# Weight tiles of odd number issued by GpSimd on the software DMA queue, in an encoder layer on eight cores

## The chip, the cores and the metric

The kernel runs on the 8 cores of one Trainium2 chip. Every core executes the same program on its own 32 of the 256 tokens; the cores exchange nothing. The metric is the device time in microseconds (us) of the slowest core.

## What is computed

One encoder layer: an embedding norm, a mixer of 12 dilated and 4 differential attention heads, and a feed-forward part that picks 16 single-neuron experts for each of 8 heads by product keys. Cut to what matters:

```python
h = layer_norm(x)                                   # (256, 2048)
qa, ka, va, qd, kd, vd = split(h @ w_in)            # w_in 2048 x 6144
mixed = concat(head_rms(dilated(qa, ka, va)), head_rms(differential(qd, kd, vd)))
h = layer_norm(ALPHA * h + mixed @ w_out)           # w_out 2048 x 2048
s = einsum('thcd,hcnd->thcn', h @ w_query, sub_keys)
idx, g = top 16 of the sums of the two top-16 lists of s, softmax
y = sum_k g_k * gelu(peer_u[idx_k] . h) * peer_v[idx_k]
out = layer_norm(ALPHA * h + y)
```

All data is float32.

## The kernel before

**Weights.** They come as 80 tiles of 128 partitions x 2048 numbers (1 MiB each, 8 KB for a partition), in the order in which they are used. Tiles 0 to 7 alternate between the part of the key weights that is rotated (`w_k_rot`, even) and the query weights of head group 0 (`w_q`, odd). Tiles 8 to 31 hold the other key weights (`w_k`, three for each of four head groups) and the query weights of groups 1 to 3 (four each). Tiles 32 to 47 are `w_v` (`V0` = 32), 48 to 63 `w_out` (`O0` = 48), 64 to 79 `w_query` (`E0` = 64). `load` (L326) issues the DMA of one tile into slot `tile % 16` of a ring of `SLOTS` = 16 slots in SBUF. Before the slot's next tile is issued, `wait_used` (L345) waits on `w_used` (for the first even tiles on `k_used`), which TensorE raises when it has read a tile. `wait_tile` (L341) is TensorE's wait for a tile.

**Queues.** All 80 tiles are issued by SP (L455 to L458) on its hardware queue, called q1 in the profile, in the order of their numbers; the queue of each DMA is served in that order. Ahead of them SP issues x in two halves of 1 MiB (L453), and between tiles 63 and 64 the 1 MiB of product keys, `keysT` (L461). ScalarE issues the small inputs on a queue of its own (q10, L499 to L503): the rows of the embedding norm, the constants, gains and lambdas. GpSimd (POOL) issues the 64 expert gathers of 1 MiB each (L481 to L494) on the software queue, q0: 32 of `peer_u`, 32 of `peer_v`, into 19 slots `rows`, of which 3 lie over the dead `hT` and 16 over the ring.

**The stages on TensorE.** The gain and bias rows of the embedding norm are spread (L992); VectorE takes the statistics of x in two halves (L654), GpSimd the power -1/2 of the variance (L473), VectorE norms h in eight pairs of columns (L666, L673), TensorE turns each pair (L1017) and ScalarE copies it to `hT`. For each pair TensorE then multiplies the queries of group 0 (L1037, odd tiles) and the rotated keys (L1027, even tiles). The query weights are carried through the key weights (L1105), turned (L984) and multiplied with `hT` to scores (L1138), batch by batch, with the softmax on VectorE and ScalarE. The value stage alternates `weigh_tokens` (L1204) and `values` (L1230): each of the 16 value steps ends the use of one `w_v` tile and so frees a slot for a `w_out` tile. Then come the head norm (GpSimd's second pow, L478), the output projection (L978 on `w_out`), the first wide norm (GpSimd's third pow, L480), the expert queries of two units (L1306 on `w_query`, 8 tiles for each unit) with key scores (L1324), and VectorE's top-k (L894 to L939). A unit's 16 row numbers release 16 gathers of `peer_u` (`pick_ready`). VectorE multiplies each gathered tile with the token rows (L962), and TensorE sums the `peer_v` rows (L978 again, on `rows`).

**What sets GpSimd's order.** It is written out: two fills, the first pow behind `emb_var`, two fills, the second pow behind `o_eps`, the third behind `wide_var`, then the gathers. GpSimd executes in that order, so that each wait holds back all that follows.

Of the kernel before, what the change touches and what calls it, by code (L numbers as in the profile page):

```python
# [83 lines left out]
O0, E0 = V0 + TILES, V0 + 2 * TILES  # L84
Z_AHEAD = 3
SLOTS = 16
# [77 lines left out]
def encoder_layer(nc, x, emb_gb, constants, w_k_rot, w_k, w_q, w_v, w_out, w_query, head_gain, lambdas, ln_gains,  # L164
# [110 lines left out]
    ALL_TILES = E0 + TILES  # L275
# [50 lines left out]
    def load(eng, tile):  # L326
        if tile < FRONT:
            i, j = divmod(tile, 2)
            source = w_k_rot[i] if j == 0 else w_q[i]
        elif tile < V0:  # L330
            g, j = divmod(tile - Q0, GROUP)
            source = w_q[g * QUERY_TILES + j] if j < QUERY_TILES else w_k[g * KEY_TILES + j - QUERY_TILES]
        else:
            source = next(array[tile - first] for array, first in (
                (w_query, E0), (w_out, O0), (w_v, V0)) if tile >= first)
        return eng.dma_start(slot(tile)[:], source).then_inc(w_in[tile % SLOTS], 16)

    def slot(tile):
        return ring[tile % SLOTS]
# [5 lines left out]
    def wait_used(eng, tile):  # L345

        i, j = divmod(tile, 2)
        if tile < FRONT and j == 0:
            eng.wait_ge(k_used, (i + 1) * (KT // ROT_TILES))
        elif tile < FRONT:  # L350
            eng.wait_ge(w_used, i + 1)
        else:
            eng.wait_ge(w_used, tile - ROT_TILES + 1)
# [94 lines left out]
    with nc.Block() as block:  # L448

        @block.sync  # L450
        def _(sp):
            x_v = x.rearrange("(t p) d -> p t d", p=P)
            for t in range(T):  # L453
                sp.dma_start(h[:, t, :], x_v[:, t, :]).then_inc(x_in[t], 16)
            for tile in range(ALL_TILES):  # L455
                if tile >= SLOTS:
                    wait_used(sp, tile - SLOTS)
                load(sp, tile)  # L458
                if tile == O0 - 1 + SLOTS:

                    sp.dma_start(keysT[:], keys_t).then_inc(keys_in, 16)  # L461
            sp.wait_ge(final_done, 1)
            sp.dma_start(out, final[:]).then_inc(stored, 16)
            sp.wait_ge(stored, 16)


        @block.gpsimd
        def _(pool):
            nc.gpsimd.memset(one_row[:], 1.0).then_inc(fills, 1)
            nc.gpsimd.memset(mhalf[:], -0.5).then_inc(fills, 1)  # L470
            pool.wait_ge(fills, 2)
            pool.wait_ge(emb_var, 1)
            nc.gpsimd.tensor_tensor(rstd[:, :, 1], rstd[:, :, 0], mhalf[:, 0:T], ALU.pow).then_inc(emb_root, 1)  # L473

            for zeros in (q_rest, q_rot):
                nc.gpsimd.memset(zeros[:], 0.0).then_inc(map_zeros, 1)
            pool.wait_ge(o_eps, 1)
            nc.gpsimd.tensor_tensor(rms[:, 1, :], rms[:, 0, :], mhalf[:, 0:PER], ALU.pow).then_inc(o_root, 1)  # L478
            pool.wait_ge(wide_var, 1)
            nc.gpsimd.tensor_tensor(rstd[:, 0, 1:2], rstd[:, 0, 0:1], mhalf[:, 0:1], ALU.pow).then_inc(wide_root, 1)  # L480
            for g in range(2 * PICKS):  # L481
                k = g % PICKS
                if g < PICKS and k % TOPK == 0:
                    pool.wait_ge(pick_ready, k // TOPK + 1)
                last = g - ROW_SLOTS
                if FREE_SLOTS <= g < ROW_SLOTS:
                    wait_used(pool, LAST_TILES + g - FREE_SLOTS)
                if 0 <= last < PICKS:
                    pool.wait_ge(dotted, last + 1)
                elif last >= PICKS:  # L490
                    pool.wait_ge(row_used, last - PICKS + 1)
                nc.gpsimd.indirect_dma_start(  # L492
                    rows[g % ROW_SLOTS][:], None, peer_u if g < PICKS else peer_v,
                    bass.IndirectOffsetOnAxis(pick_row[:, k:k + 1], 0)).then_inc(row_in[g % ROW_SLOTS], 16)  # L494
# [909 lines left out]
```

## Time and profile before

| | us |
|---|---|
| median of three runs | 478.39 (477.94 to 478.57) |
| the profiled execution, its own time | 478.08 |
| its span (core 6, the slowest) | 476.2 |
| spans of cores 0 to 7 | 475.7, 472.5, 475.6, 474.0, 475.8, 472.0, 476.2, 471.0 |

Mean granted TensorE clock of the cores: 0.742 to 0.752. In the profile PE is TensorE's matmuls, PEld its weight loads, DVE VectorE, ACT ScalarE, POOL GpSimd, SP the sync engine; SPq, POOLq and ACTq are the queues on which an engine issues DMAs. The DMA share is the mean busy share of the core's 16 DMA engines, and GB/s what they moved. "To landing" is the time from the issue of a DMA to its full semaphore. Times are us from the start of the span.

### The profile page before, as it was taken

What the parts mean: (1) busy time and instruction counts of PE and PEld (TensorE: products, weight loads), DVE (VectorE), ACT (ScalarE), POOL (GpSimd) and SP (SyncE); (2) the same over time, 40 slices, a digit from 0 to 9 for tenths busy, and PEclk for the clock granted to TensorE, in tenths of its full rate; (3) what the DMA queues carried; (4) which work ended last, traced back from release to release, by engine and by line L of the source; (5) the groups of instructions that cost most, each with busy time, mean ns of one, the idle gap of its engine ahead of it and who ended that gap; (6) DMA issues with size and microseconds to landing.
All of it is one profiled execution on the core that took longest, in us unless ns stands there. A gap on an engine that the chain in (4) does not pass through costs nothing.

```text
span 476.2 us, 5982 instructions; the slowest of 8 cores (471.0 to 476.2 us)
## 1 busy us (share of the span) xinstructions
PE 307.2 (65%) x2618; PEld 130.4 (27%) x2618; DVE 158.5 (33%) x323; ACT 45.2 (9%) x110; POOL 93.6 (20%) x75
## 2 busy tenths in 40 slices
PE   5699999999999999989685331000000465656663
PEld 1244435655658555522232010000000000000000
DVE  2822055313132111120206019999996200000002
ACT  1201112111221100030010011000000100000000
POOL 0100000000000000000002722888886222200000
PEclk9999999999999999968788555555555555555556
DMA  7999999999999899999999999999999999999991
GB/s 222 268 345 345 341 348 332 349 317 343 331 341 348 303 319 337 340 347 343 346 343 338 321 332 348 341 345 338 343 334 323 349 331 338 343 347 344 337 353 54
DMA packets 21807, 155.53 MB, mean 327 GB/s; under 512 B 2434, under 2 KB 2690, under 8 KB 2962
## 3 DMA queue, kind: packets, MB, share of 16 engines
q1 hardware_dynamic: 12096, 87.30, 54.4%
q0 software_dynamic: 9216, 67.11, 41.2%
q10 hardware_dynamic: 468, 0.72, 0.8%
q8 instruction: 21, 0.34, 0.3%
q14 instruction: 6, 0.05, 0.0%
HBM read 154.86 MB, written 0.26 MB: 326 GB/s over the span
## 4 chain that ended last, share of the span: by engine, by line
PE 42%; DMA 15%; another core or an unknown queue 12%; POOL 9%; DVE 4%; issue 2%; ACT 2%; ACTq 0%; SPq 0%
PE bank L978 12%; DMA rows<-peer_v,pick_row 10%; POOL rows L492 9%; PE bank L1138 7%; PE bank L1204 6%; DMA ring<-w_query 5%; PE bank L1105 5%; PE bank L1230 3%; PE bank L1037 3%; PE bank L984 2%; PE bank L1249 1%; PE bank L1145 0%; ACT qw L544 0%; PE bank L1292 0%
## 5 line engine op out<-in xcount | busy, mean ns | idle before, releaser
L978 PE MATMUL bank<-rows,spread_coef 128*32 128x512 f32 x256 | 61.9, 1060 | 110.5 <-DMA rows<-peer_v,pick_row 110.5
L962 DVE CUSTOM_DVE_ANT_0 rows<-rows,x_rep 128x2048 f32<-128x2048 f32 x32 | 71.3, 2287 | 4.4 <-DMA rows<-peer_u,pick_row 4.3
L492 POOL DMA_INDIRECT rows<-peer_v,pick_row x32 | 46.5, 1454 | 39.2 <-PE bank L978 27.7
L492 POOL DMA_INDIRECT rows<-peer_u,pick_row x32 | 43.9, 1370 | 49.9 <-DVE pick_row L937 40.7
L978 PEld LDWEIGHTS bank<-rows,spread_coef 128*32 128x32 f32 x256 | 6.5, 141 | 165.8 <-DMA rows<-peer_v,pick_row 165.8
L867 DVE BATCH_NORM_STATS2 wide_stats<-bank 128x6 f32<-128x512 f32 x2 | 1.4, 699 | 120.8 <-PE bank L978 120.8
L478 POOL TENSOR_TENSOR rms<-rms,mhalf 128x4 f32<-128x4 f32 x1 | 1.0, 1013 | 187.0 <-DVE rms L859 187.0
L1306 PE MATMUL bank<-ring,h1T 128*32 128x256 f32 x256 | 22.1, 503 | 16.0 <-DMA ring<-w_query 12.8
L1027 PE MATMUL bank<-ring,hT 128*128 128x512 f32 x64 | 32.0, 647 | 0.0
L1204 PE MATMUL bank<-probsT,h 128*128 128x512 f32 (+2 forms) x76 | 31.6, 545 | 0.0
L1138 PE MATMUL bank<-hT,qwT_even 128*128 128x256 f32 x96 | 25.8, 393 | 0.0
L1105 PE MATMUL bank<-ring,qT_rest 32*32 32x512 f32 x416 | 22.1, 600 | 1.2 <-ACT qT_rest L532 0.7
L1037 PE MATMUL bank<-ring,hT 128*32 128x128 f32 x512 | 18.6, 281 | 3.6 <-DMA ring<-w_q 2.2
L1138 PEld LDWEIGHTS bank<-hT,qwT_even 128*128 128x128 f32 x96 | 16.5, 190 | 7.1 <-issue 4.1
L852 DVE COPY zT<-bank 128x512 f32<-128x512 f32 x8 | 5.5, 692 | 38.4 <-PE bank L1204 38.4
L1138 PE MATMUL bank<-hT,qwT_odd 128*128 128x256 f32 x64 | 18.2, 397 | 0.0
L978 PE MATMUL bank<-ring,mixT 128*32 128x512 f32 x128 | 17.4, 711 | 0.0
L1230 PE MATMUL bank<-ring,zT 128*32 128x128 f32 x512 | 17.2, 275 | 0.3 <-ACT zT L603 0.3
L1306 PEld LDWEIGHTS bank<-ring,h1T 128*32 128x32 f32 x256 | 9.4, 139 | 28.0 <-DMA ring<-w_query 16.5
L992 PE MATMUL bank<-emb_row,one_row 1*128 1x512 f32 x16 | 13.2, 970 | 5.9 <-DMA emb_row<-emb_gb 5.9
L1027 PEld LDWEIGHTS bank<-ring,hT 128*128 128x128 f32 x64 | 12.4, 205 | 14.8 <-issue 14.8
L1230 PEld LDWEIGHTS bank<-ring,zT 128*32 128x32 f32 x512 | 13.1, 109 | 10.6 <-issue 10.3
(168 smaller groups left out, 255.6 us busy)
## 6 DMA issues: line engine op xcount, KB each, us to landing
ring<-w_q SPq DMA_DIRECT2D x16, 1024.0 KB, 27.9
ring<-w_v SPq DMA_DIRECT2D x16, 1024.0 KB, 24.8
ring<-w_out SPq DMA_DIRECT2D x16, 1024.0 KB, 9.4
ring<-w_query SPq DMA_DIRECT2D x16, 1024.0 KB, 19.6
ring<-w_k SPq DMA_DIRECT2D x12, 1024.0 KB, 32.7
ring<-w_k_rot SPq DMA_DIRECT2D x4, 1024.0 KB, 25.0
h<-x SPq DMA_DIRECT2D x2, 1024.0 KB, 9.4
keysT<-keys_t SPq DMA_DIRECT2D x1, 1024.0 KB, 12.9
```

Source lines behind the costliest of these rows:

```text
L492: nc.gpsimd.indirect_dma_start(rows[g % ROW_SLOTS][:], None, peer_u if g < PICKS else peer_v, bass.IndirectOffsetOnAxis(pick_row[:, k:k + ...
L962: nc.vector.tensor_tensor_reduce(u_rows[:], u_rows[:], x_rep[:], 1.0, 0.0, ALU.mult, ALU.add, pre[:, k:k + 1]).then_inc(dotted, 1)
L978: ins = nc.tensor.matmul(out_bank[n * OWN:(n + 1) * OWN, :], stationary, tile[:, n * W:(n + 1) * W], start=start, stop=stop)
L984: ins = nc.tensor.transpose(out_bank[:, i * P:(i + 1) * P], src[:, i * P:(i + 1) * P], ident)
L992: nc.tensor.matmul(bank[in_bank][:], one_row[:], emb_rows[part][:, q * 512:(q + 1) * 512], start=True, stop=True).then_inc(mark, 1)
L1027: ins = nc.tensor.matmul(bank[b][:], hT[:, kt, t * P:(t + 1) * P], rot_weights(kt), start=(kt == 0), stop=(kt == KT - 1))
L1037: ins = nc.tensor.matmul(query_bank(g)[n * OWN:(n + 1) * OWN, 0:DH], hT[:, kt, 0:OWN], slot(query_tile(g, kt))[:, c:c + DH], start=(kt == ...
L1105: ins = nc.tensor.matmul(bank[QW_BANKS[c]][n * OWN:(n + 1) * OWN, :], qT_rest[rows_r, b, n * OWN:(n + 1) * OWN], slot(key_tile(b, tile_of( ...
L1138: nc.tensor.matmul(score_bank(b), qwT(b)[:, kt, :], hT[:, kt, :], start=(kt == 0), stop=False)
L1204: ins = nc.tensor.matmul(z_bank(d)[:, columns], h[:, k, d * P:(d + 1) * P], probsT[:, k, columns], start=(k == 0), stop=(k == T - 1))
L1230: ins = nc.tensor.matmul(bank[b][n * OWN:(n + 1) * OWN, 0:DH], zT[:, kt, i * P + n * OWN:i * P + (n + 1) * OWN], slot(V0 + kt)[:, c:c + DH ...
L1306: ins = nc.tensor.matmul(bank[QUERY_BANK[u]][n * OWN:(n + 1) * OWN, 0:2 * P], h1T[:, i, n_of * OWN:(n_of + 1) * OWN], slot(tile)[:, c:c + ...
```

## The change

SP issues tiles 0, 2, ..., 78 only, and `keysT` behind tile 62 in place of 63. GpSimd issues the 40 odd tiles on the software queue with the same `load` and the same wait for the slot, in three stretches: tiles 1 and 3 ahead of its wait for `emb_var`; tiles 5 to 61 behind the two fills and ahead of its wait for `o_eps`; tiles 63 to 79 behind the second pow and ahead of the wait for `wide_var`. Bytes, slots, semaphores and their counts, and what the other engines do stay as they are.

```diff
--- before.py
+++ after.py
@@ -452,11 +452,11 @@
             x_v = x.rearrange("(t p) d -> p t d", p=P)
             for t in range(T):
                 sp.dma_start(h[:, t, :], x_v[:, t, :]).then_inc(x_in[t], 16)
-            for tile in range(ALL_TILES):
+            for tile in range(0, ALL_TILES, 2):
                 if tile >= SLOTS:
                     wait_used(sp, tile - SLOTS)
                 load(sp, tile)
-                if tile == O0 - 1 + SLOTS:
+                if tile == O0 - 2 + SLOTS:
 
                     sp.dma_start(keysT[:], keys_t).then_inc(keys_in, 16)
             sp.wait_ge(final_done, 1)
@@ -468,14 +468,24 @@
         def _(pool):
             nc.gpsimd.memset(one_row[:], 1.0).then_inc(fills, 1)
             nc.gpsimd.memset(mhalf[:], -0.5).then_inc(fills, 1)
+
+            def odd_tiles(first, last):
+                for tile in range(first, last, 2):
+                    if tile >= SLOTS:
+                        wait_used(pool, tile - SLOTS)
+                    load(pool, tile)
+
+            odd_tiles(1, 5)
             pool.wait_ge(fills, 2)
             pool.wait_ge(emb_var, 1)
             nc.gpsimd.tensor_tensor(rstd[:, :, 1], rstd[:, :, 0], mhalf[:, 0:T], ALU.pow).then_inc(emb_root, 1)
 
             for zeros in (q_rest, q_rot):
                 nc.gpsimd.memset(zeros[:], 0.0).then_inc(map_zeros, 1)
+            odd_tiles(5, E0 - 1)
             pool.wait_ge(o_eps, 1)
             nc.gpsimd.tensor_tensor(rms[:, 1, :], rms[:, 0, :], mhalf[:, 0:PER], ALU.pow).then_inc(o_root, 1)
+            odd_tiles(E0 - 1, ALL_TILES)
             pool.wait_ge(wide_var, 1)
             nc.gpsimd.tensor_tensor(rstd[:, 0, 1:2], rstd[:, 0, 0:1], mhalf[:, 0:1], ALU.pow).then_inc(wide_root, 1)
             for g in range(2 * PICKS):
```

GpSimd at the start of the program, before (`fills`, `emb_var`: the semaphores of its own fills and of VectorE's variances; ring_77 is slot 1, ring_79 slot 3, `rstd` and `q_rest`, `q_rot` the targets of the pow and of the fills):

```order
L469 MEMSET one_row 1x128
L470 MEMSET mhalf 128x4
L473 ISA
L473 TENSOR_TENSOR rstd<-rstd,mhalf 128x2 [waits emb_var,fills]
L476 MEMSET q_rest 128x256
L476 MEMSET q_rot 128x256
L478 TENSOR_TENSOR rms<-rms,mhalf 128x4 [waits o_eps]
```

and with the change:

```order
L469 MEMSET one_row 1x128
L470 MEMSET mhalf 128x4
L336 DMA ring_77<-w_q 128x2048
L336 DMA ring_79<-w_q 128x2048
L481 ISA
L481 TENSOR_TENSOR rstd<-rstd,mhalf 128x2 [waits emb_var,fills]
L484 MEMSET q_rest 128x256
L484 MEMSET q_rot 128x256
L336 DMA ring_81<-w_q 128x2048
L336 DMA ring_83<-w_q 128x2048
L336 DMA ring_85<-w_k 128x2048
```

Two issues now stand ahead of the wait for `emb_var`, and the odd tiles from 5 on stand behind the pow and the fills that follow that wait.

GpSimd around its second pow, with the change (ring_89 is slot 13 for tile 61, ring_91 slot 15 for tile 63, ring_77 slot 1 for tile 65; before, only the third pow stood behind the second, and the gathers behind that):

```order
L336 DMA ring_89<-w_out 128x2048 [waits w_used]
L487 TENSOR_TENSOR rms<-rms,mhalf 128x4 [waits o_eps]
L336 DMA ring_91<-w_out 128x2048 [waits w_used]
L336 DMA ring_77<-w_query 128x2048 [waits w_used]
L336 DMA ring_79<-w_query 128x2048 [waits w_used]
```

The second pow now stands between tiles 61 and 63; six more odd tiles (69 to 79) follow these rows, then the third pow with its wait for `wide_var`, then the gathers.

SP around `keysT`, before (ring_90, ring_91: slots of tiles 62 and 63; ring_76 that of tile 64):

```order
L336 DMA ring_90<-w_out 128x2048 [waits w_used]
L336 DMA ring_91<-w_out 128x2048 [waits w_used]
L461 DMA keysT<-keys_t 128x2048
L336 DMA ring_76<-w_query 128x2048 [waits w_used]
L336 DMA ring_77<-w_query 128x2048 [waits w_used]
L336 DMA ring_78<-w_query 128x2048 [waits w_used]
```

and with the change:

```order
L336 DMA ring_90<-w_out 128x2048 [waits w_used]
L461 DMA keysT<-keys_t 128x2048
L336 DMA ring_76<-w_query 128x2048 [waits w_used]
L336 DMA ring_78<-w_query 128x2048 [waits w_used]
L336 DMA ring_80<-w_query 128x2048 [waits w_used]
```

`keysT` stays in SP's queue, now between tiles 62 and 64 and with the even tiles alone around it.

## Rows read from the trace of the kernel before

**Rows 1.** The page: busy share of the DMA engines in 40 slices.
```profile
DMA  7999999999999899999999999999999999999991
```

**Rows 2.** Windows, core 6: stretch, busy time of five engines, PEclk, DMA share, GB/s.
```profile
264.00:272.00 8.00, 2.49 (x24) 0.60 (x16) 0.00 (x0) 0.00 (x0) 6.15 (x7) 0.50 0.99 323
30.00:160.00 130.00, 125.59 (x1284) 72.48 (x1284) 40.77 (x123) 23.12 (x61) 0.00 (x0) 1.00 1.00 339
...
163.00:166.00 3.00, 3.00 (x43) 2.01 (x40) 0.00 (x0) 0.59 (x1) 0.00 (x0) 1.00 0.72 193
```

**Rows 3.** Windows of cores 3 and 7, columns as above.
```profile
264.00:272.00 8.00, 3.13 (x32) 1.01 (x32) 0.00 (x0) 0.28 (x1) 6.11 (x8) 0.59 0.99 357
...
163.00:166.00 3.00, 3.00 (x41) 1.56 (x37) 0.00 (x0) 0.59 (x1) 0.00 (x0) 1.00 1.02 415
```

**Rows 4.** Timeline, core 6: start, duration, engine, line, work [idle before, releaser].
```profile
13.15 2.47 DVE L654 BATCH_NORM_STATS2 emb_stats<-h 128x6 f32<-128x512 f32 x4 [2.66 <-DMA h<-x]
...
19.88 1.08 PE L1017 MATMUL bank<-cst,h 128*128 128x128 f32 x4 [0.61 <-DVE h L673]
...
23.15 1.08 PE L1037 MATMUL bank<-ring,hT 128*32 128x128 f32 x16 [2.19 <-DMA ring<-w_q]
...
24.16 1.22 PE L1027 MATMUL bank<-ring,hT 128*128 128x512 f32 x1
```

**Rows 5.** Core 6: SP's issues at 1.66 and 3.53: size, us to landing.
```profile
ring<-w_k_rot SPq DMA_DIRECT2D x1, 1024.0 KB, 14.4
...
ring<-w_k_rot SPq DMA_DIRECT2D x1, 1024.0 KB, 22.9
```

**Rows 6.** Core 7: timeline, and SP's issues at 1.65 and 2.85.
```profile
11.43 2.47 DVE L654 BATCH_NORM_STATS2 emb_stats<-h 128x6 f32<-128x512 f32 x4 [2.23 <-DMA h<-x]
...
20.59 4.66 PE L1027 MATMUL bank<-ring,hT 128*128 128x512 f32 x7
...
ring<-w_k_rot SPq DMA_DIRECT2D x1, 1024.0 KB, 14.2
...
ring<-w_k_rot SPq DMA_DIRECT2D x1, 1024.0 KB, 19.5
```

**Rows 7.** Core 6: value steps, SP's w_out issues, time from issue to landing.
```profile
163.66 1.08 PE L1230 MATMUL bank<-ring,zT 128*32 128x128 f32 x32
...
166.59 1.08 PE L1230 MATMUL bank<-ring,zT 128*32 128x128 f32 x32
...
163.14 43.55 SPq L336 DMA_DIRECT2D ring<-w_out  x16
...
DMA to landing us min/median/max: 5.8/8.0/9.0
```

**Rows 8.** Core 7: value step 1, SP's first w_out issue, its landing.
```profile
159.04 1.08 PE L1230 MATMUL bank<-ring,zT 128*32 128x128 f32 x32
...
158.52 0.33 SPq L336 DMA_DIRECT2D ring<-w_out  x1
...
ring<-w_out SPq DMA_DIRECT2D x1, 1024.0 KB, 6.5
```

**Rows 9.** Core 6: first gather; queues in 258.4:263.3, then in 263.4:265.4.
```profile
258.38 1.15 POOL L492 DMA_INDIRECT rows<-peer_u,pick_row  x1 [25.35 <-DVE pick_row L937]
...
q1 hardware_dynamic: 207, 1.54, 99.8%
...
q1 hardware_dynamic: 42, 0.31, 53.6%
q0 software_dynamic: 32, 0.26, 50.6%
```

**Rows 10.** Chain of core 6: TensorE goes on after unit 0's last tile.
```profile
244.50 1.07 PE bank L1306 x16
```

**Rows 11.** Core 6: POOL's second and third pow.
```profile
204.54 1.01 POOL L478 TENSOR_TENSOR rms<-rms,mhalf 128x4 f32<-128x4 f32 x1 [187.00 <-DVE rms L859]
...
232.48 0.55 POOL L480 TENSOR_TENSOR rstd<-rstd,mhalf 128x1 f32<-128x1 f32 x1 [26.92 <-DVE rstd L873]
```

## The prediction

> **What bounds the kernel now.** The DMA row comes first [rows 1]: 37 of 40 slices stand at 9, and only the first (7), the 14th (8; 155 to 167) and the last (1) don't. Then the windows [rows 2]: 339 GB/s from 30 to 160, but 193 GB/s at a share of 0.72 from 163 to 166. So the kernel takes as long as its bytes need, plus the time in which the queues stand dry; an engine that computes later costs nothing unless it makes them dry. The one such place is at 163. There the ring is full of `w_v` tiles, and the first `w_out` tile can be issued only when TensorE has done the first value step (163.14, [rows 7]). Core 6 loses (339 - 193) / 339 x 3 = 1.3 us in it.
>
> What sets that moment is the start of TensorE's dense work. Core 6 starts its first rotated keys at 24.16 and its second value step at 163.66, 139.5 apart [rows 4, 7]; core 7, which starts at 20.59, is at the same step at 159.04, 138.5 apart [rows 6, 8]. The distance doesn't depend on the start, so a late start arrives whole at the value stage. And the start hangs on DMAs: VectorE waits for the second half of x (13.15), and core 6 waits 2.19 us for tile 1 (until 23.15) with all else ready at 20.96 (19.88 + 1.08) [rows 4].
>
> **The change, part by part.** The profiled execution of 478.08 is the base; the median is 0.3 above it.
>
> *SP* loses 40 issues, which nobody waited for. Nothing.
>
> *GpSimd* gains 40 issues. The trace has no plain DMA issued there; the nearest row is a gather, 1.15 for the first [rows 9]. 40 x 1.15 = 46 us of an engine that is idle up to 258. The time of the issuer is therefore free; what counts is how late, and beside what, the packets of this queue run. That matters in four places:
>
> 1. *The front.* Tiles 1 and 3 are issued at about 1 us, while x (2 MiB) is still in SP's queue. The gather issued at 258.38 shows the delay of the software queue: no packet of q0 before 263.3, 32 of them in the next two us [rows 9]. I take 4.9 us, so q0 starts at about 6, when the first half of x is nearly in. From then on q0 and q1 share: 32 packets against 42 [rows 9], about half each. The second half of x then lands together with tile 1, when three MiB are in. Before, the third MiB (tile 0) landed at 1.66 + 14.4 = 16.1 [rows 5] against 13.15 for x: x is 2.9 later. Tile 0 and tile 3 share next, both in by the fifth MiB, at 3.53 + 22.9 = 26.4 [rows 5]. TensorE could start on tile 1 at 20.96 + 2.9 = 23.9 and on tile 0 one step later, but tile 0 comes at 26.4: the rotated keys start 26.4 - 24.16 = **2.2 later on core 6**. On core 7 x landed at 11.43 and the third MiB at 1.65 + 14.2 = 15.85, so h is 4.4 later; its fifth MiB (2.85 + 19.5 = 22.4) is in before 20.59 + 4.4 = 25.0. **4.4 later on core 7.** Bounds: nothing, if q0's first packet comes after x is in; and if q0 starts at once, x ends only with the fourth MiB (core 6: 23.0), h is 9.9 later and the rotated keys 20.96 + 9.9 + 1.0 - 24.16 = 7.7. I take the gather's delay, as it is the only row of that queue when it was empty.
>
> 2. *The first `w_out` tile.* The 2.2 us arrive at 163.14, and core 6's queue is dry already: +2.2. Core 7's first one took 6.5 to land [rows 8] where the least is 5.8 [rows 7], so its queue held only 0.7 more: 4.4 - 0.7 = 3.7 dry.
>
> 3. *The second `w_out` tile, number 49,* now goes through the software queue. SP's 5.8 are 3.1 of data (1 MiB at 339) and 2.7 around them; my estimate is that 1.1 of these lie ahead of the data. Tile 48's data end 4.2 after its issue. The next steps come 1.6 and 4.5 later (the value steps are 2.9 apart, 163.66 and 166.59 [rows 7], the first pair 1.6): tile 49's first packet is due at 1.6 + 4.9 = 6.5, and tile 50, by SP, at 4.5 + 1.1 = 5.6. So the queues are dry from 4.2 to 5.6: **+1.4**, on every core; behind that two tiles are always on the way. Bounds 0 and 2.3 (6.5 - 4.2).
>
> 4. *The hand-over to the gathers.* TensorE goes on after unit 0's last tile at 244.5 [rows 10]; 8 tiles x 3.1 = 24.8 are then still to come, until 269.3, or 268 for the last byte. The first gather's packets come at 263.4: 4.6 of cover. `keysT` now sits in the even queue alone, so at equal shares tile 70 comes one tile (3.1) later than the last of the eight did, and so do the gathers: 1.5 of cover is left on core 6. Cores whose cover is thinner may run dry: +0.5, bounds 0 and 3.1.
>
> A dry core isn't all loss. In 163 to 166, where core 6 made 193, core 7 made 415 instead of 339 [rows 3]: it gains 0.22 of the time. Core 7 is dry for 3.7 + 1.4 = 5.1, which gives core 6 1.1 back. **Sum for core 6:** 2.2 + 1.4 + 0.5 - 1.1 = **+3.0**, so 478.08 + 3.0 = 481.1, and 481.4 as a median; I say 481.5.
>
> Costed at nothing: GpSimd's wait for `emb_var` keeps tiles 5 to 15 back until about 21, but TensorE, which takes some 10 us for each pair of tiles from 24 on, needs tile 5 only past 40. The second pow (204.54) and the third (232.48) [rows 11] stand behind tile 61 and tile 79, whose slots come free with the step before; an issue of 1.15 can push them by under 1 us, and TensorE's output projection and expert queries there wait for DMAs anyway. If the DMAs were early, these two would be late next.
>
> Of the delay I took 4.9, the Trainium skill, "DMA: Bandwidth & Descriptors", section "Latency and other measured facts", says that the first byte takes about 1 us on the software path and 0.6 us on the hardware path. By that, term 3 would be nothing and the front would be at its upper bound; the row of this trace speaks against it, and it is the third rival.
>
> **The rivals.**
> - *No change.* If the first software issue starts late enough to leave x alone, terms 1 and 2 vanish, and what is left is under 1 us: 478.4 to 479.3. For it: both queues end on the same DMA engines and both run at the same rate, and a first use may be slower than the gather's 4.9. Against: x needs until 13. The Trainium skill, same page, section "Issuing engines are not separate DMA queues", says that DMAs of several issuers interleave on the same engines and that only the issuer's time is saved; by that rule this is the case to expect, and of the interleaving the trace agrees (32 packets beside 42 [rows 9]).
> - *Faster.* Core 6 loses its wait of 2.19 for tile 1, as tile 1 no longer stands behind tile 0. That decides if x is in before q0 starts, by about 11.4, and tile 1 still by 21. Then the first value step comes 2.2 earlier, but only the 1.3 us lost at 163 can be won: 478.4 - 1.3 = 477.1.
> - *A long front.* q0 starts with q1: 7.7 at the front, term 3 nothing; with 0.22 of a like delay on core 7 (1.9 at most) given back, 478.4 + 5.8 + 0.5 = 484.7, or 486 without the gift.
> - *A lower rate with both queues at work.* From 264 to 272, the only stretch with both, core 6 made 323 instead of 339 [rows 2]: 5% of the 240 us of weights is +11, 490. Against: core 3 made 357 there [rows 3].
>
> **How the numbers follow.** A measurement of this kernel tells 0.2% (1 us) from no change. The forecast has 0.48, with its own range of 479.5 to 484; no change 0.19; faster 0.13; the long front 0.13; the lower rate 0.07. Faster by over 0.2% is 0.13, the same 0.19, slower 0.48 + 0.13 + 0.07 = 0.68. The range goes from the faster case (477.0) through the long front to 488; the lower rate's case lies outside it, and the far end of the faster one.
>
> **What would show it.** Right: VectorE's second wait for x ends near 16 on core 6 (13.15 before), q0 carries packets from 6 on, the first w_out issue is at 165 to 166 on core 6 and near 163 on core 7, and the window of three us behind it shows far less than 193 GB/s; from there to the end all is as before, only later. Wrong: x as early as before, which gives no change; 339 GB/s not reached in 30 to 160; or a new dry place around 268.

## The result, and the profile after

| | before | with the change |
|---|---|---|
| median, us | 477.96 (477.63 to 479.39, 8 runs) | 479.50 (479.11 to 480.18, 8 runs) |
| ratio, 95% interval | | 1.0024 [1.0015, 1.0033] |
| the profiled execution's own time | 478.08 | 479.61 |
| its slowest core | 6: 476.2 | 2: 477.8 |
| spans of cores 0 to 7 | in the table ahead of the prediction | 474.8, 475.7, 477.8, 475.8, 475.2, 476.6, 476.1, 475.8 |

The change makes the kernel slower by 0.24%, 1.5 us in the profiled executions, where 3.1 were forecast. Executions in a second state, in which a die shows a lower granted clock and the time is some 5% longer, are left out of every ratio and median here.

In the two profiled executions core 6, the slowest before, ends where it ended (476.2, now 476.1); core 7 ends 4.8 later (471.0, now 475.8), and core 2 2.2 later. The mean over the eight is 474.1 before and 476.0 after. The core numbers must not be read as fixed parts, though. Before, in each of the pairs 0 and 1, 2 and 3, 4 and 5, 6 and 7, one core gets fewer bytes in the first 30 us than the other, and in three of the pairs it also starts its dense work over 2 us later. Which core that is changes from one execution to the next: core 6 starts its rotated keys at 24.16 here, but at 20.41 in e13 (below), whose front is the same. On one chip (beside e15 below), over 34 executions of before and 12 of the change, core 6 goes from 475.4 to 476.3 and core 7 from 475.0 to 476.5; the faster core of a pair goes from 474.0 to 476.0, the slower one from 475.9 to 477.0, the mean of the eight from 474.9 to 476.5. So the fast cores lose most of their lead and the slow ones lose about 1 us too. That core 6 loses nothing is the luck of two executions.

The page of the profile: GB/s in 40 slices before (core 6); after (core 2), the DMA busy share, GB/s, and the two queues of the weights.

```profile
GB/s 222 268 345 345 341 348 332 349 317 343 331 341 348 303 319 337 340 347 343 346 343 338 321 332 348 341 345 338 343 334 323 349 331 338 343 347 344 337 353 54
...
DMA  8999999999999799999999999999999999999990
GB/s 229 331 339 347 342 338 339 339 331 335 342 336 337 252 309 337 342 344 348 339 346 335 317 338 346 339 329 357 344 323 339 344 340 331 337 344 341 343 331 38
...
q0 software_dynamic: 14976, 109.06, 66.4%
q1 hardware_dynamic: 6336, 45.35, 28.9%
```

The 14th slice is still the only weak one behind the first, 7 where it was 8 [rows 1]: 252 GB/s on core 2, against 303 on core 6 before. The second slice is fuller (331, against 268). Most of it lies in the stretch from 16 to 24, in which the mean over the eight cores goes from 293 GB/s to 325.

**The front, core 6.** The timeline after; lines behind L482 are 10 higher than before.

```profile
15.43 2.47 DVE L664 BATCH_NORM_STATS2 emb_stats<-h 128x6 f32<-128x512 f32 x4 [5.36 <-DMA h<-x]
...
1.33 1.29 POOL L336 DMA_DIRECT2D ring<-w_q  x2 [0.35 <-issue]
...
22.15 1.09 PE L1027 MATMUL bank<-cst,h 128*128 128x128 f32 x4 [0.61 <-DVE h L683]
23.17 1.08 PE L1047 MATMUL bank<-ring,hT 128*32 128x128 f32 x16
24.18 2.08 PE L1037 MATMUL bank<-ring,hT 128*128 128x512 f32 x2
```

The second half of x is waited for until 15.43 instead of 13.15 [rows 4], 2.3 longer. But the matmuls on tile 1 (23.17) show no wait, where 2.19 stood before, and the rotated keys start at 24.18, where they started at 24.16. The issues of the same core, tile 0 by SP at 1.65 and tile 1 by GpSimd at 1.33, with the time to landing:

```profile
ring<-w_k_rot SPq DMA_DIRECT2D x1, 1024.0 KB, 20.9
...
ring<-w_q POOLq DMA_DIRECT2D x1, 1024.0 KB, 16.1
```

Tile 0 is there at 1.65 + 20.9 = 22.55, tile 1 at 17.4: neither is late.

**The front, core 7**, same view:

```profile
15.02 2.47 DVE L664 BATCH_NORM_STATS2 emb_stats<-h 128x6 f32<-128x512 f32 x4 [6.03 <-DMA h<-x]
...
23.77 2.75 PE L1037 MATMUL bank<-ring,hT 128*128 128x512 f32 x4
```

Here x is 3.6 later (11.43 before) and the keys start 3.2 later (20.59 before) [rows 6]: a core that had next to no wait for a tile to give up (0.33 for tile 1) pays nearly in full. Over the eight cores x comes 3.1 later (12.2, now 15.3) and the keys start 2.0 later (22.0, now 24.1); the mean wait for tile 1 ahead of them was 1.0 before and is nothing on all eight cores after.

**The value stage.** SP's first `w_out` issues on core 6, then on core 7 and 2:

```profile
161.90 16.61 SPq L336 DMA_DIRECT2D ring<-w_out  x4
...
161.08 4.92 SPq L336 DMA_DIRECT2D ring<-w_out  x2
...
162.62 4.92 SPq L336 DMA_DIRECT2D ring<-w_out  x2
```

Core 6 issues its first `w_out` tile 1.2 *earlier* than before (163.14, [rows 7]), core 7 2.6 later (158.52, [rows 8]); the mean of the eight cores is 1.7 later (160.2, now 161.9). Why core 6 needs 1.3 us less than before from its first rotated keys to this issue isn't known. The windows after, core 6, then core 7, then core 2 (last two columns: DMA share, GB/s):

```profile
0.00:30.00 30.00, 19.88 (x46) 7.88 (x46) 12.28 (x27) 4.80 (x7) 6.11 (x17) 1.00 0.91 290
160.00:170.00 10.00, 9.68 (x146) 5.89 (x146) 1.38 (x2) 1.76 (x3) 0.85 (x2) 1.00 0.80 254
30.00:150.00 120.00, 116.05 (x1245) 66.10 (x1245) 38.94 (x117) 21.77 (x57) 8.46 (x16) 1.00 1.00 340
...
0.00:30.00 30.00, 20.28 (x58) 8.34 (x62) 12.96 (x29) 4.89 (x8) 6.10 (x17) 1.00 0.94 271
160.00:170.00 10.00, 10.00 (x144) 5.75 (x144) 1.05 (x2) 1.17 (x2) 1.05 (x2) 1.00 1.02 373
...
163.00:166.00 3.00, 3.00 (x38) 1.50 (x37) 0.00 (x0) 0.59 (x1) 0.53 (x1) 1.00 0.57 112
```

and the two windows before, core 6 and then core 7:

```profile
0.00:30.00 30.00, 19.95 (x44) 8.08 (x44) 12.29 (x27) 4.80 (x7) 1.70 (x9) 1.00 0.91 266
160.00:170.00 10.00, 9.68 (x139) 6.07 (x141) 1.38 (x2) 1.55 (x3) 0.00 (x0) 1.00 0.89 297
...
0.00:30.00 30.00, 23.54 (x71) 9.85 (x72) 15.45 (x35) 5.38 (x8) 1.69 (x9) 1.00 0.93 304
160.00:170.00 10.00, 10.00 (x118) 5.14 (x112) 1.38 (x2) 0.59 (x1) 0.00 (x0) 1.00 1.00 375
```

Read the two columns together. Before, the core that had its bytes early (7: 304 GB/s in the first 30 us) was also the one whose TensorE started early (20.59), so its ring emptied as early as it filled. With the change the core with more bytes early is no longer the one that starts early: in three of four pairs it sees x last (core 6: 290 GB/s and 15.43; core 7: 271 and 15.02). Its ring is full of tiles sooner, against a release that is not sooner by as much, and it stands dry longer: share 0.80 instead of 0.89 on core 6, 112 GB/s in 163 to 166 on core 2. Core 7, with fewer bytes early, doesn't run dry at all although it starts 3.2 later.

The fourth pair separates the bytes from the start. Core 0 has 307 GB/s early, issues its first `w_out` tile at 160.51 and has a share of 0.87 from 160 to 170; core 1 has 261, issues it 2.3 later and has 0.96. In all four pairs of the change, of its second profile (e15), of e1 and of e5 the core with more bytes early is the one that is drier. So a core's dry time goes by the release of a slot less the moment in which the ring is full.

The same windows over all eight cores give the account (means of eight rows each, GB/s, and what the difference is in us at 339):

| stretch | before | after | loss | odd tiles from 5 on alone (e16) |
|---|---|---|---|---|
| 0 to 30 | 284.9 | 282.4 | 0.2 us | 284.3 |
| 30 to 150 | 338.5 | 337.6 | 0.3 us | 337.8 |
| 150 to 175 | 336.0 | 317.6 | 1.4 us | 338.4 |

1.4 + 0.3 + 0.2 = 1.9 us is the shift of the mean span (474.1 to 476.0). Behind 175 nothing is lost: from there to 440 a core moves a mean of 89.7 MB before and 89.8 after. The slowest core moved by only 1.6 (476.2 to 477.8), and it is another core.

### The profile page after: what moved, and what is told of

Read it like the earlier page. It is cut to its first block, busy times and chain, and to the rows that moved or that the text cites. A ratio compares the mean times of both kernels' runs of the same rounds, so it can differ in the third digit from the quotient of the medians.

```text
span 477.8 us, 5982 instructions; the slowest of 8 cores (474.8 to 477.8 us)
## 1 busy us (share of the span) xinstructions
PE 308.0 (64%) x2618; PEld 131.1 (27%) x2618; DVE 159.3 (33%) x323; ACT 45.2 (9%) x110; POOL 122.5 (26%) x115
## 4 chain that ended last, share of the span: by engine, by line
PE 46%; another core or an unknown queue 25%; DMA 8%; DVE 4%; ACT 1%; issue 1%; POOL 0%; ACTq 0%
PE bank L988 16%; DMA ring<-w_query 8%; PE bank L1148 7%; PE bank L1214 6%; PE bank L1115 5%; PE bank L1240 3%; PE bank L1047 3%; PE bank L994 2%; PE bank L1259 1%; PE bank L1316 1%; PE bank L1155 0%; ACT qw L554 0%; PE bank L1343 0%; PE bank L1278 0%
## 5 line engine op out<-in xcount | busy, mean ns | idle before, releaser
L972 DVE CUSTOM_DVE_ANT_0 rows<-rows,x_rep 128x2048 f32<-128x2048 f32 x32 | 72.2, 2286 | 12.3 <-DMA rows<-peer_u,pick_row 12.2
L502 POOL DMA_INDIRECT rows<-peer_v,pick_row x32 | 51.9, 1623 | 40.9 <-PE bank L988 28.0
L502 POOL DMA_INDIRECT rows<-peer_u,pick_row x32 | 46.0, 1436 | 41.8 <-DVE pick_row L947 32.6
L1316 PE MATMUL bank<-ring,h1T 128*32 128x256 f32 x256 | 21.9, 505 | 11.0 <-DMA ring<-w_query 7.8
L1115 PE MATMUL bank<-ring,qT_rest 32*32 32x512 f32 x416 | 22.1, 600 | 1.2 <-ACT qT_rest L542 0.7
L336 POOL DMA_DIRECT2D ring<-w_out x8 | 4.3, 536 | 56.8 <-PE bank L1240 55.6
L1037 PEld LDWEIGHTS bank<-ring,hT 128*128 128x128 f32 x64 | 12.1, 200 | 14.2 <-issue 14.2
L1316 PEld LDWEIGHTS bank<-ring,h1T 128*32 128x32 f32 x256 | 9.7, 141 | 22.3 <-DMA ring<-w_query 10.5
```

Of the source, the lines that this page charges most:

```text
L502: nc.gpsimd.indirect_dma_start(rows[g % ROW_SLOTS][:], None, peer_u if g < PICKS else peer_v, bass.IndirectOffsetOnAxis(pick_row[:, k:k + ...
L972: nc.vector.tensor_tensor_reduce(u_rows[:], u_rows[:], x_rep[:], 1.0, 0.0, ALU.mult, ALU.add, pre[:, k:k + 1]).then_inc(dotted, 1)
L1037: ins = nc.tensor.matmul(bank[b][:], hT[:, kt, t * P:(t + 1) * P], rot_weights(kt), start=(kt == 0), stop=(kt == KT - 1))
L1115: ins = nc.tensor.matmul(bank[QW_BANKS[c]][n * OWN:(n + 1) * OWN, :], qT_rest[rows_r, b, n * OWN:(n + 1) * OWN], slot(key_tile(b, tile_of( ...
L1316: ins = nc.tensor.matmul(bank[QUERY_BANK[u]][n * OWN:(n + 1) * OWN, 0:2 * P], h1T[:, i, n_of * OWN:(n_of + 1) * OWN], slot(tile)[:, c:c + ...
```

## The experiments

The question is where the loss is made: at the front, where tiles 1 and 3 on the software queue take turns with x and make it late, or behind it, by every tile on that queue, by tile 49 (the prediction's third term) or at the hand-over to the gathers (its fourth). The expectations number their theories, and the numbers change their meaning. In e1 to e5, theory 1 is the front and tile 49 together and theory 2 a small price for every tile of the software queue; in e9, e15 and e16, theory 1 is the front alone and theory 2 a price of the other tiles.

e1, e2, e3, e5, e9, e13, e14 and e16 are the kernel before with one edit. A function `soft(tile)` says which tiles GpSimd issues, in the same three places as in the change; SP leaves these out. Their tiles have a semaphore of their own for each slot. These runs differ only in the condition that `soft` returns, so that is what their diffs show.

| run | software queue carries | ratio to before | x waited for until | rotated keys start |
|---|---|---|---|---|
| before | no weights | 1 | 12.2 | 22.0 |
| change | 1, 3, ..., 79 | 1.0024 [1.0015, 1.0033] | 15.3 | 24.1 |
| e1 | 1, 3 | 1.0029 [1.0019, 1.0040] | 15.2 | 23.9 |
| e2 | 17, 19, ..., 79 | 1.0010 [0.9999, 1.0021] | 12.2 | 21.9 |
| e3 | 48 | 1.0006 [0.9995, 1.0018] | 12.2 | 22.1 |
| e5 | odd but w_out's | 1.0022 [1.0011, 1.0032] | 15.4 | 24.1 |
| e10 | none; x behind tile 0 | 1.0071 [1.0045, 1.0096] | 16.3 | 25.1 |
| e6 | none; small inputs late | 1.0002 [0.9987, 1.0016] | 12.4 | 21.1 |
| e7 | as change; small inputs late | 1.0023 [1.0014, 1.0033] | 15.4 | 24.2 |
| e8 | as change, and keysT | 1.0027 [1.0012, 1.0042] | 15.3 | 24.0 |
| e11 | none; TensorE waits for tile 2 | 1.0046 [1.0029, 1.0064] | 12.6 | 26.9 |
| e12 | none; TensorE waits for tile 3 | 1.0104 [1.0081, 1.0127] | 12.7 | 30.2 |
| e9 | 5, 7, ..., 79 | 1.0040 [1.0019, 1.0061] | 12.6 | 22.4 |
| e15 | as change, again | 1.0029 [1.0017, 1.0040] | 15.3 | 24.0 |
| e16 | as e9, again | 1.0008 [0.9995, 1.0021] | 12.1 | 21.9 |
| e13 | 5, 7, ..., 63 | 0.9996 [0.9983, 1.0009] | 12.2 | 21.9 |
| e14 | 65, 67, ..., 79 | 1.0004 [0.9992, 1.0015] | 12.2 | 22.3 |

The last two columns are means over the eight timelines of a run, in us. The kernel before took 477.96 beside the change, 478.32 beside e1 to e5, 478.64 beside e10 and e6 to e8, 478.50 beside e13 to e16, and 484.08 beside e9, e11 and e12. These last three ran on a slower chip.

The mean span of the eight cores, over all executions of a run, tells more than the time of the slowest core: its standard error is about 0.1 us. Beside e1 to e5 it is 474.9 before, 476.3 in e1 and e5, 475.0 in e2 and e3. Beside e13 to e16 it is 474.9 before, 476.5 with the change, 475.2 in e16, 475.0 in e13 and 474.9 in e14. Every run that has tiles 1 and 3 on the software queue is 1.5 to 1.8 us longer than the kernel before it, by this mean (e7 and e8 too); those of these two groups that leave the two tiles on SP are at most 0.3 longer.

**e1, the front alone.**

```diff
+    def soft(tile):
+        return tile in (1, 3)
...
+            soft_tiles(0, 5)
             pool.wait_ge(fills, 2)
             pool.wait_ge(emb_var, 1)
```

> Only tiles 1 and 3 go through GpSimd's software queue; the 38 other odd tiles are back on SP. Theory 1 (the time is made at two places only: x is shared with tiles 1 and 3 at the front, and the queues stand dry around the first w_out tiles): the second half of x lands as late as with the change (VectorE's second statistics near 15.0 to 15.5 on all cores instead of 11.4 on some and 13.2 on others), the dense rotated keys start at 23 to 25 on every core, the cores that were early lose 3 to 4, and the slowest core little: ratio to the kernel before 1.000 to 1.002. Theory 2 (every tile that crosses the software queue costs a little, 1.5 us / 40 each): nothing to be seen, 1.000, with core ends spread as before. The two differ in the ends of the cores: theory 1 wants the mean of the cores' spans 1 to 1.5 longer and their spread halved, theory 2 neither.

1.0029: two tiles of 80 cost as much as all 40 do. The share in the 14th slice is 6 on its slowest core, its x and its key start are those of the change, and the mean span is 1.5 longer, as expected. The ratio is above the 1.000 to 1.002 expected, as the slow cores are not spared.

**e2, everything but the front**: SP keeps tiles 0 to 15 and the even ones.

```diff
+        return tile > SLOTS and tile % 2 == 1
```

> SP issues all tiles of the first filling of the ring (0 to 15), GpSimd the odd tiles from 17 on. Theory 1: x and the dense start as in the kernel before; the second w_out tile (49) still goes through the software queue, so 0.5 to 1.4 us are lost around it and nothing elsewhere: ratio 1.001 to 1.003. Theory 2: 32 of 40 tiles keep their price, ratio 1.002 and spread over the whole weight stage (MiB 6 to 40 would take longer than before). If the front is the whole cause, 1.000.

1.0010: x comes at 12.2 as before, and what is left is under the 0.2% that a measurement tells and 0.1 us in the mean span.

**e3, the issuer of the first `w_out` tile**, only tile 48 on the software queue:

```diff
+        return tile == O0
...
+            soft_tiles(5, E0 - 1)
             pool.wait_ge(o_eps, 1)
```

> One tile alone is issued by GpSimd: 48, the first w_out tile, the one whose issue finds the queues nearly empty. This doubles the suspected delay: with 4.9 from issue to first packet instead of about 1.1 every core whose queue is empty at that issue stands dry for up to 3.8 more. Theory 1: the stretch from 160 to 170 moves 1 MiB less on such cores, the slowest core ends 1.5 to 3.5 later, ratio 1.003 to 1.007. Theory 2: one tile of 40, no difference, 1.000.

1.0006. If a software issue into a dry queue cost what the third term said, this tile, the one for which the queue is dry, would show it. It doesn't, where 1.003 to 1.007 was expected: a miss for that term. (Its one trace makes 326 GB/s from 150 to 175 against 336 before, which would be 0.8 us, but the mean span over 12 executions shows only 0.1.) **e5** takes it from the other side, all of `w_out` on SP:

```diff
+        return tile % 2 == 1 and not O0 <= tile < E0
```

> As the change, but all 16 w_out tiles are issued by SP; 32 odd tiles stay with GpSimd, tiles 1 and 3 among them. Theory 1: the front is as in the change (dense start 23 to 25), but the delay of tile 49 is gone: MiB 40 to 60 take 0.5 to 1.4 less than in the change, ratio to before 1.000 to 1.002. Theory 2: 32/40 of the loss stays, 1.002.

1.0022 against 1.0024: nothing is won that the intervals could show. The trace of the change says why. Queues of core 6 in 162.5:166.7, 166.7:167.4 and 167.4:168.4 (packets, MB, share of the 16 engines), where GpSimd issues tile 49 at 163.83:

```profile
q1 hardware_dynamic: 124, 0.99, 76.6%
...
q0 software_dynamic: 15, 0.12, 71.9%
q1 hardware_dynamic: 21, 0.07, 33.3%
...
q0 software_dynamic: 42, 0.34, 99.0%
q1 hardware_dynamic: 4, 0.00, 0.2%
```

Tile 48, issued at 161.90, has packets until 167.4, 5.5 behind its issue and not the 4.2 of the prediction, and those of tile 49 begin by 166.8, 3.0 after the issue and not 4.9. They meet; there is no gap.

**e10, x late without a software queue.** SP loads the first half of x, tile 0, then the second half:

```diff
-            for t in range(T):
-                sp.dma_start(h[:, t, :], x_v[:, t, :]).then_inc(x_in[t], 16)
-            for tile in range(ALL_TILES):
+            sp.dma_start(h[:, 0, :], x_v[:, 0, :]).then_inc(x_in[0], 16)
+            load(sp, 0)
+            sp.dma_start(h[:, 1, :], x_v[:, 1, :]).then_inc(x_in[1], 16)
+            for tile in range(1, ALL_TILES):
```

> The kernel before with one swap in SP's queue: first half of x, tile 0, second half of x, tile 1 and on. No software queue before the gathers. Theory 1a (what costs is that 1 MiB of a tile goes into SBUF ahead of the second half of x, by whichever queue): VectorE's second statistics near 15 to 16 and the dense start at 23.5 to 25 on all cores, as with tiles 1 and 3 on the software queue, and the same ratio, 1.002 to 1.003. Theory 1b (the software queue at the front costs by itself, by its descriptors or its turns): this kernel is at 1.000 to 1.001.

1.0071, all on the hardware queue: a late x costs without any software queue. x comes 4.1 later than before and the keys start 3.0 later (core 6: 25.34). The size is a miss, as 1.002 to 1.003 was expected: the keys start only 1.0 later than with the change, yet the queues make 285 GB/s from 150 to 175, where the change makes 318. Why one more us costs so much here is open.

**e6 and e7, less beside x.** ScalarE issues the per-head gain and the lambdas (256 KB in small packets on q10) only behind its last copy to `hT`; e6 is before, e7 the change with that edit.

> The kernel before, but ScalarE issues gain_h and lambdas (640 of the small packets on q10) only after its last copy to hT, near 60. Theory 1 (the late cores before are those whose front is slowed by these packets, 239 GB/s from 16 to 24): tile 1 is in before the first pairs are turned on all cores, the dense start is 20.5 to 21.5 everywhere, the spread of the cores' ends falls and the slowest core ends 1 to 2.5 earlier, ratio 0.995 to 0.998. If the bytes are all that counts, 1.000.

> The same edit on the changed kernel. Theory 1: the wait that the change takes from the late cores (tile 1) is then nobody's wait, but x still shares with tile 1 until three MiB are in: second statistics near 14.5, dense start 23 to 24, ratio to before 1.000 to 1.002, and to the kernel before with the same edit 1.003 to 1.005. If the three-way turns of the queues were the cause, the two edited kernels would be equal.

e6 starts the keys 0.9 earlier than before and gains nothing (1.0002), a miss. Before, the mean of 150 to 175 is already at 336 of 339, so that an early start has almost nothing to win. And e6 fills its ring earlier as well: it makes 298 GB/s in the first 30 us against 285, and 326 from 150 to 175. e7 changes nothing of the change's loss (x comes at 15.4, not at the 14.5 expected), so the small packets are not its cause.

**e8, keysT on the software queue** behind tile 63, so that GpSimd's queue and not SP's carries the extra MiB ahead of the hand-over to the gathers.

> The change, with keysT issued by GpSimd behind tile 63 in place of SP behind tile 62. This tests the hand-over (fourth term of the prediction): if the even queue's extra MiB delays unit 0 and the first gathers, the first gather comes up to 3 earlier here and the ratio falls by up to 0.001; the mean of MiB 60 to 100 was as before in the changed kernel, so theory 1 expects no difference from the change: 1.002 to 1.003.

1.0027, as the change. Which of the two queues carries `keysT` isn't what matters: the first gather is issued at a mean of 263.8, no earlier than with the change (262.0).

**e11 and e12, TensorE alone late.** Before, with one wait ahead of the first dense matmuls and no DMA moved:

```diff
             turn_h(0)
             pe.wait_ge(emb_b_out, 4)
+            wait_tile(pe, 2)
```

e12 waits for tile 3 in the same place.

> The kernel before, all weight tiles on SP in the old order, x untouched; TensorE alone waits for tile 2 to land ahead of its first dense step. Tile 2 lands near 22.4 to 26.4, so the dense start should be 23.5 to 27.5, mean about 25.4, instead of 20.5 to 24.2 (mean 22.0). Theory 1 (the late start of TensorE's dense work is what costs, whatever makes it late, because it makes the queues dry at the first w_out tile): ratio 1.004 to 1.009, and the stretch from MiB 40 to 60 2 to 4 longer than before. Rival (the order or the mixing of the transfers at the front costs, and the late start only goes with it): 1.000 to 1.001.

> The same with tile 3, which lands near 25.5 to 29: dense start 26.5 to 30, mean about 28.3. Theory 1: about one us of time for one more of the start, now that the queues are dry on every core: ratio 1.009 to 1.015. Rival: 1.000 to 1.001.

1.0046 and 1.0104, that is +2.2 and +5.0 us, for key starts some 5 and 8 later than the 22.0 of before. A late start is enough to cost, with x in time and all queues as they were. On this chip e9 (below) reads 1.0040 with its keys at 22.4, so the ratio of e11 alone would show little; the place shows it. From 150 to 175 e9 makes a mean of 331 GB/s, e11 291 and e12 245. It is the place of the prediction: core 6 of e11 and of e12 in 160 to 170,

```profile
160.00:170.00 10.00, 9.33 (x122) 6.33 (x122) 1.97 (x4) 1.44 (x3) 0.00 (x0) 1.00 0.63 210
...
160.00:170.00 10.00, 9.22 (x67) 6.74 (x68) 2.30 (x7) 1.74 (x5) 0.00 (x0) 1.00 0.44 160
```

against 0.89 and 297 before. It doesn't arrive whole, though: 5 us late at the start are 2.2 at the end.

**e9, the odd tiles from 5 on**, with 1 and 3 back on SP:

```diff
+        return tile % 2 == 1 and tile > 3
```

> As the change, but tiles 1 and 3 stay with SP behind x: 38 of the 40 odd tiles go through the software queue. Theory 1: x and the dense start as in the kernel before, nothing of the 1.5 us is left: ratio 0.999 to 1.001. Theory 2 (each tile on the software queue costs a little): 38/40 of the loss, 1.002 or more.

1.0040 where 0.999 to 1.001 was expected: a miss, and one that spoke for a price of the other tiles, as x was in time. On core 6 the DMAs stand half empty around the hand-over to the gathers,

```profile
265.00:272.00 7.00, 3.55 (x60) 1.71 (x59) 3.24 (x10) 0.00 (x0) 2.70 (x3) 0.95 0.51 163
```

but it ran on the chip that is 1.2% slower, without the change beside it. So the change, e9 and its two parts (e13: `3 < tile < E0`; e14: `tile > E0`) were run together on one more chip.

> The change itself, so that the three kernels beside it have it on the same chip. It measured 1.0024 [1.0015, 1.0033] on another chip, and 1.002 to 1.003 is expected here. If the front carries the loss (theory 1), the version with tiles 1 and 3 on the hardware queue, beside it in this run, stands at 1.000 to 1.001. If the 38 odd tiles behind the front carry a part of their own (theory 2), the two stand alike.

> Odd tiles from 5 on through GpSimd, 1 and 3 on SP, a second time. The first time it measured 1.0040 [1.0019, 1.0061] where 0.999 to 1.001 was expected, on a chip on which the kernel before took 484.84 us. Theory 1 (the 38 tiles cost nothing, the first measurement was a matter of that chip's memory rate at the hand-over to the gathers): 0.999 to 1.002. Theory 2 (the hand-over to the gathers runs dry on one core, core 6 above all, whichever chip it is): 1.002 to 1.005, with 2 to 4 us of transfer time unused between 255 and 300 us on core 6.

> As the one beside it, but the sixteen w_query tiles are all SP's again: odd tiles 5 to 63 through GpSimd. If the software queue matters only where the weight stream hands over to the gathers (w_query's eight odd tiles, which stand on GpSimd ahead of the gathers' own issues), this gives 0.999 to 1.001, and the first gather comes as early behind tile 71 as before. If the thirty tiles of w_v and w_out cost by themselves, it stands with the one beside it, 1.002 to 1.004.

> The complement: only the odd tiles of w_query (65 to 79) through GpSimd, all others on SP. If the hand-over is the place: 1.002 to 1.004, with the transfer queue dry for 1 to 3 us between 255 and 300 us. If the loss of the 38 tiles comes from w_v and w_out, or is none: 0.999 to 1.001.

The change is at 1.0029 again, the 38 tiles without the front at 1.0008, and their two parts at 0.9996 and 1.0004. The front carries the loss on this chip. GpSimd's issues of 38 MiB of weights on a second queue neither cost nor gain what can be measured. On the chip of e9 this isn't shown, and why e9 ran dry at the hand-over isn't settled. With the change the first gather is issued at 261.66 on core 6 (258.38 before, [rows 9]), yet 255 to 272 holds a share of 1.00 there:

```profile
261.66 1.04 POOL L502 DMA_INDIRECT rows<-peer_u,pick_row  x1 [31.51 <-DVE pick_row L947]
...
255.00:272.00 17.00, 9.79 (x124) 4.78 (x120) 6.04 (x23) 0.00 (x0) 7.90 (x9) 0.80 1.00 313
```

In e9 core 6 issues it only at 268.69. One core of the slower chip may have used up its cover; that is a guess, and the change itself wasn't run on that chip.

## Why the prediction was right in direction and twice too large

- **What bounds the kernel: held.** The DMA queues do, and 160 to 170 is the place that changed: 1.4 of the 1.9 us are lost in 150 to 175.
- **The delay of the software queue in the front: held.** GpSimd issues at 1.33; in 1.4:6.2 core 6 has packets of q1 and q10 alone, and two of q0 by 7.0, so the delay is 4.9 to 5.7 there, and about 4.5 on the earliest of the eight cores; 4.9 was taken. The Trainium skill, "DMA: Bandwidth & Descriptors", section "Latency and other measured facts", has about 1 us to the first byte on this path; this trace differs, with nothing for 4.9 us here and 3.0 for tile 49, and the measurement decides.
- **The queues take turns: held, by packets.** Core 6 with the change, 7 to 15, packets, MB and share of each queue:

```profile
q0 software_dynamic: 122, 0.99, 41.8%
q1 hardware_dynamic: 118, 0.84, 32.8%
q10 hardware_dynamic: 122, 0.39, 16.7%
```

  The prediction shared the time between two queues; a third one, with the small packets of ScalarE's inputs, took as many turns.
- **Term 1, x: held, a little smaller.** +2.3 on core 6 (2.9 forecast), +3.6 on core 7 (4.4).
- **Term 1, the rotated keys on core 6: the step that failed.** The prediction let them wait for tile 0, in with the fifth MiB at 26.4, "2.2 later". Tile 0 came at 22.55 and the start was 24.18, 0.0 later: the 2.3 of x took the place of the 2.19 for tile 1. No core waits for tile 0 or tile 1: tile 0 lands between 21.0 and 23.2 on the eight cores, and the latest key start is 25.19 (core 1). The 26.4 was a row of before, of a core that was served slowly in that stretch. Core 6 in 16 to 24, before and after: windows, then q10's packets, MB and share.

```profile
16.00:24.00 8.00, 3.83 (x25) 2.08 (x24) 6.78 (x17) 1.76 (x3) 1.26 (x3) 1.00 1.00 239
...
q10 hardware_dynamic: 142, 0.12, 17.0%
```

```profile
16.00:24.00 8.00, 3.03 (x25) 2.02 (x24) 7.61 (x19) 1.76 (x3) 4.39 (x9) 1.00 0.99 341
...
q10 hardware_dynamic: 199, 0.19, 6.7%
```

  The 102 x 8 us = 0.82 MB or 2.4 us between these rows are not the gain of a further queue alone. Before, with one queue of weights, one core of each pair made 235 to 242 GB/s in this stretch and the other 336 to 358; with the change the eight make 293 to 355. The mean goes from 293 to 325, 0.26 MB or 0.8 us. Without q10's late packets (e6) all eight make 341 to 351. So both the small packets and the place in the pair count, and how they work together isn't shown. The landing of a tile may not be carried over from a stretch in which other queues stood beside it, nor from one core of a pair.
- **Why the number came as near as it did: luck.** Without the wait for tile 0 the prediction's own terms give 20.96 + 2.9 + 1.0 - 24.16 = 0.7 for the keys of core 6 and 0.7 + 1.4 + 0.5 - 1.1 = 1.5 in all, the 1.5 that was measured; but terms 3, 4 and the gift in it are not what happened. The mean over the cores is the better test: keys 2.0 later, the first `w_out` issue 1.7 later, the mean span 1.9 longer in the profiles and 1.6 over all executions of e15, with nothing added for terms 3 and 4.
- **Term 2: wrong on both cores, in opposite ways.** It added the late start whole to the dry time, with the bytes that are in by then held as before. Core 6 had 24 GB/s x 30 us = 0.72 MB more in, so that its ring was full 2.1 us earlier, and its slot was free 1.2 earlier: 0.9 more of dry time, as the share of 160 to 170 says (0.89 to 0.80). Core 7's slot was free 2.6 later, but it had 33 x 30 = 0.99 MB less in, 2.9 us, and it was never dry (3.7 forecast). A change at the front moves both ends of the dry time. The signs named ahead missed here too: the first `w_out` issue was to be at 165 to 166 on core 6 and near 163 on core 7, and was at 161.90 and 161.08. Far less than 193 GB/s behind it was seen on core 2 (112) and not on core 6 (229).
- **Term 3, tile 49: not there.** +1.4 forecast; e3 and e5 show nothing, e16 makes 338 GB/s from 150 to 175 with tile 49 on the software queue, and the rows of tile 49 have no gap.
- **Term 4, the hand-over: the delay was there, its price wasn't.** The gathers were to come 3.1 later and are issued 3.3 later on core 6; but the share stays at 1.00 there (0.5 us forecast), and nothing is lost behind 175.
- **The gift of the neighbour** is real in its rate (373 on core 7 while core 6 makes 254) and was on the wrong side: core 7 received it.
- **The rivals.** "A lower rate with both queues" is out: 340 GB/s in 30 to 150 against 339 [rows 2]. "No change" by the rule of the Trainium skill, same page, "Issuing engines are not separate DMA queues", is what e16, e13 and e14 show for the 38 tiles behind the front, and the trace agrees with it there. Tiles 1 and 3 interleave as well, and that is what costs, as they do so with something that is waited for. "Faster" had its wait for tile 1 gone, but needed x in time. "A long front" needed q0 to start with q1.

What a microsecond of late start costs isn't settled: on the chips on which before took 478.0 to 478.6, mean starts up to 22.3 give 0.9996 to 1.0010, 23.9 to 24.2 give 1.0022 to 1.0029, and 25.1 (e10) 1.0071; on the slower chip 26.9 gives only 1.0046.

## What to carry to other kernels

Before moving DMAs to a second queue, look for a load that something waits for at that moment: the queues take turns packet by packet (122, 118 and 122 here), so each further queue takes its turn from the one that is waited for. Count a ring's dry time as release minus full, per core, and move both with the change. Compare means over the cores, since a core changes its part in its pair from one execution to the next. Behind the front a second issuer for the same bytes was worth nothing here, as one queue already ran at 339 GB/s.

## What was not expected of the hardware

- The first packet of a plain DMA issued by GpSimd came about 4.5 to 5.7 us after the issue at the start of the program, and 2.4 to 3.2 after the issue of tile 49 on the four cores whose queues stood dry then (core 6: 3.0). The issue itself holds GpSimd for less than the 1.15 of the gather that the prediction took:

```profile
L336 POOL DMA_DIRECT2D ring<-w_out x8 | 4.3, 536 | 56.8 <-PE bank L1240 55.6
```

- Two cores of a pair are served unequally while small packets run on a queue of their own: before, from 16 to 24, 239 GB/s on core 6 with 17.0% of the engines' time in 142 packets of q10, 346 on core 7 with 3.2% in 103.
- In a pair of cores one is dry and the other gains at the same time (254 and 373 GB/s in 160 to 170), so a pair loses less than its dry core shows.
